# Two transformer blocks: ScalarE's weight split one tile earlier, and the attention's steps moved by a slot

### What is the reference?

```python
q, k, v, glu_in, gates = split(rms_norm(x, norm_mix_pre) @ w_in)      # 12 heads of 128 in 3 groups of dilation
s = einsum(q, k) * Dh ** -0.5 + bias                                  # per group, causal, dilated window
o, m, l = softmax parts of each group                                 # output, row max, denominator
w = l * exp(m - max(m over groups))
a = sum(w * o over groups) / sum(w over groups)                       # heads merged across the groups
c = silu(layer_norm(causal_depthwise_conv(c_val * sigmoid(c_gate))))  # 31 taps
g = sigmoid(gates + b_gate)
mixed = g_a * (a @ w_attn_out) + g_c * (c @ conv_pw)
```

### Which lines change?

On ScalarE the high part of piece n + 3 is made ahead of the removal of tile n rather than behind it, and the copy of the finished head (`attention_hi`), the turned probabilities and both exponentials stand in other slots or places. On VectorE the normalisation, the shift of the row maxima and the low part of the finished head (`attention_lo`) stand one slot later. TensorE's list is unchanged.

```diff
@@ -995,11 +995,16 @@
                                bias=vec("conv_ln_b_2", m)).then_inc(silu_ready, 1)
 
             for n in range(SLOTS):
+                w_to_hi("heads", 0, n + 3)
+                if head_at(n, 10) is not None:
+                    attention_hi(head_at(n, 10))
                 if n < 9 * HEADS and n % 9 in (3, 4, 5):
                     j, g = n // 9, n % 9 - 3
                     act.wait_ge(v_turned, NG * j + g + 1)
-                    act.activation(qkv[j % 2][:, g, :], ps[:, 1, :], ACT.Copy) \
-                       .then_inc(v_back, 1)
+                    act.activation(qkv[j % 2][:, g, :], ps[:, 1, :], ACT.Copy).then_inc(v_back, 1)
+                for t in range(4):
+                    if head_at(n, 6 + t) is not None:
+                        turned_probs(head_at(n, 6 + t), t)
                 if n in CONV_AT:
                     conv_out(CONV_AT[n])
                 if n == MEAN_AT + 3:
@@ -1009,8 +1014,8 @@
                 piece_used("heads", n)
                 if n < 9 * HEADS and n % NG:
                     act.activation(qkv[n // 9 % 2][:, n % 9, :].rearrange("p (r l) -> p r l", r=R),
-                                   tile_psum(TILE_BANKS[n % 3], False).rearrange("p (l r) -> p r l", r=R), ACT.Identity) \
-                       .then_inc(tile_read, 1)
+                                   tile_psum(TILE_BANKS[n % 3], False).rearrange("p (l r) -> p r l", r=R),
+                                   ACT.Identity).then_inc(tile_read, 1)
                 elif n < 9 * HEADS:
                     act.activation(qkv[n // 9 % 2][:, n % 9, :], tile_psum(TILE_BANKS[n % 3], False), ACT.Identity) \
                        .then_inc(tile_read, 1)
@@ -1019,19 +1024,12 @@
                     act.activation(gates2[:, t, :], tile_psum(TILE_BANKS[n % 3], False), ACT.Sigmoid,
                                    bias=vec("b_gate_2", t)) \
                        .then_inc(tile_read, 1)
-                w_to_hi("heads", 0, n + 3)
-                if head_at(n, 9) is not None:
-                    attention_hi(head_at(n, 9))
-                if head_at(n, 0) is not None:
-                    exps(head_at(n, 0), 0)
                 if head_at(n, 1) is not None:
-                    j = head_at(n, 1)
-                    exps(j, 1)
-                if head_at(n, 3) is not None:
-                    exp_shares(head_at(n, 3))
-                for t in range(4):
-                    if head_at(n, 5 + t) is not None:
-                        turned_probs(head_at(n, 5 + t), t)
+                    exps(head_at(n, 1), 0)
+                if head_at(n, 2) is not None:
+                    exps(head_at(n, 2), 1)
+                if head_at(n, 4) is not None:
+                    exp_shares(head_at(n, 4))
                 for m in CENTRED_AT.get(n, ()):
                     act.wait_ge(centred, m + 1)
                     square(SQ["ln"] + m, cin2[:, m, 0:SEQ], sq[:, m % 2, 0:SEQ])
@@ -1546,28 +1544,24 @@
             start_sum(SEQ)
             for n in range(SLOTS):
                 t = TAPS_TO[n]
-                if head_at(n, 4) is not None or head_at(n, 5) is not None:
-                    for t in range(TAPS_TO[n], min(TAPS_TO[n] + 2, TAPS_TO[n + 1])):
-                        tap(t)
-                    t = min(TAPS_TO[n] + 2, TAPS_TO[n + 1])
-                    if head_at(n, 4) is not None:
-                        share_factors(head_at(n, 4))
-                        normalised(head_at(n, 4), 0)
-                    else:
-                        normalised(head_at(n, 5), 1)
-                waits = any(head_at(n, off) is not None for off in (0, 1, 9))
+                if head_at(n, 6) is not None:
+                    normalised(head_at(n, 6), 1)
+                waits = any(head_at(n, off) is not None for off in (0, 1))
                 before_lo = TAPS_TO[n + 1] if waits else (TAPS_TO[n] + TAPS_TO[n + 1]) // 2
                 for tt in range(t, before_lo):
                     tap(tt)
                 w_to_lo("heads", 0, n + 3)
-                if head_at(n, 9) is not None:
-                    attention_lo(head_at(n, 9))
+                if head_at(n, 10) is not None:
+                    attention_lo(head_at(n, 10))
                 if head_at(n, 0) is not None:
                     nat_biased(head_at(n, 0))
                 if head_at(n, 1) is not None:
                     res_biased(head_at(n, 1))
-                if head_at(n, 3) is not None:
-                    shift(head_at(n, 3))
+                if head_at(n, 4) is not None:
+                    shift(head_at(n, 4))
+                if head_at(n, 5) is not None:
+                    share_factors(head_at(n, 5))
+                    normalised(head_at(n, 5), 0)
                 for tt in range(max(t, before_lo), TAPS_TO[n + 1]):
                     tap(tt)
                 if n in CONV_AT:
```

### Where does the old version spend its time?

How to read it: one execution, slowest core, us unless ns; L and a number is a source line. 1 busy time by engine, 2 the same in 40 slices (tenths; PEclk the granted TensorE clock), 3 DMA queues, 4 the chain that set the end, 5 groups by cost and what they waited for, 6 DMA issues and landing times.

```text
span 1649.6 us, 24134 instructions
## 1 busy us (share of the span) xinstructions
PE 1590.9 (96%) x9246; PEld 1408.3 (85%) x9246; DVE 1108.0 (67%) x1544; ACT 549.6 (33%) x742; POOL 34.3 (2%) x65
## 2 busy tenths in 40 slices
PE   8999999899999999989999999999998999999996
PEld 8999999899999988868887878877786788887885
DVE  5334456589888842277899998875556899887223
ACT  5123323342222232243333333556233322222231
POOL 1110000000000000000001001000000000000000
PEclk9999999899999999989999999999998999999998
DMA  4443212222323333323332222222322323332332
GB/s 168 122 122 96 93 52 90 64 90 90 89 89 91 96 95 114 102 70 93 98 90 83 77 84 84 80 75 82 97 90 63 100 92 102 91 100 89 113 104 76
DMA packets 43904, 152.51 MB, mean 92 GB/s; under 512 B 5850, under 2 KB 5862, under 8 KB 43840
## 3 DMA queue, kind: packets, MB, share of 16 engines
q1 hardware_dynamic: 41760, 147.26, 28.7%
q0 software_dynamic: 2080, 4.34, 1.1%
HBM read 149.44 MB, written 4.51 MB: 93 GB/s over the span
## 4 chain that ended last, share of the span: by engine, by line
PE 80%; DVE 14%; ACT 3%; DMA 1%; issue 1%; POOL 0%; DVEq 0%; SPq 0%; ACTq 0%
PE ps L464 77%; DVE work L1406 6%; DVE wlo L1088 2%; ACT whi L774 1%; DVE res L1150 1%; PE ps L562 1%; PE ps L651 1%; DVE tmp L1146 1%; PE ps L724 1%; DMA stats_dram<-head_stats 1%; DVE acc L1129 1%; ACT probs L973 0%; DMA raw<-w_dram 0%; DVE peaks L1450 0%; ACT L1019 0%
## 5 line engine op out<-in xcount | busy, mean ns | idle before, releaser
L464 PE MATMUL ps<-xh,whi 128*128 128x258 f32 (+2 forms) x2048 | 579.6, 331 | 16.2 <-DVE wlo L1088 8.9
L464 PE MATMUL ps<-xh,wlo 128*128 128x258 f32 (+2 forms) x2048 | 572.2, 328 | 0.0
L464 PE MATMUL ps<-xl,whi 128*128 128x258 f32 (+2 forms) x2048 | 571.8, 328 | 0.0
L1088 DVE TENSOR_TENSOR wlo<-raw,whi 128x1024 fp32r<-128x1024 f32 x272 | 331.9, 1220 | 167.2 <-ACT whi L774 166.6
L774 ACT ACTIVATE whi<-raw 128x1024 fp32r<-128x1024 f32 x272 | 287.0, 1058 | 438.4 <-DMA raw<-w_dram 438.2
L464 PEld LDWEIGHTS ps<-xh,whi 128*128 128x128 f32 x2048 | 347.8, 191 | 49.8 <-issue 17.2
L464 PEld LDWEIGHTS ps<-xh,wlo 128*128 128x128 f32 x2048 | 346.6, 190 | 33.8
L464 PEld LDWEIGHTS ps<-xl,whi 128*128 128x128 f32 x2048 | 347.2, 190 | 31.6 <-issue 0.5
L1406 DVE SCALAR_TENSOR_TENSOR work<-cin,vecs,work 128x512 f32<-128x512 f32 x240 | 180.2, 751 | 6.8
L464 PE MATMUL ps<-fh,whi 128*128 128x512 f32 x352 | 137.1, 390 | 2.3 <-DVE stage L1163 1.2
L464 PE MATMUL ps<-fl,whi 128*128 128x512 f32 x352 | 137.0, 389 | 0.0
(11 more groups left out here) (201 smaller groups left out, 1510.9 us busy)
## 6 DMA issues: line engine op xcount, KB each, us to landing
raw<-w_dram SPq DMA_DIRECT2D x272, 512.0 KB, 3.5
bias_copies_dram<-bias_rows_dram POOLq DMA_DIRECT2D x12, 192.0 KB, 3.8
res<-x_dram SPq DMA_DIRECT2D x8, 264.0 KB, 6.1
out_dram<-res SPq DMA_DIRECT2D x8, 256.0 KB, 2.1
dftp<-dftp_dram POOLq DMA_DIRECT2D x1, 550.7 KB, 4.6
bias<-bias_copies_dram POOLq DMA_DIRECT2D x4, 128.0 KB, 2.3
bias<-bias_copies_dram POOLq DMA_DIRECT2D x8, 64.0 KB, 2.5
vecs<-vec_dram SPq DMA_DIRECT2D x1, 364.0 KB, 8.2
```

Of the source, the lines that this page charges most:

```text
L464: last = pe.matmul(ps[:, bank, 0:b - a], w[:, slot, cols], xx[:, k, a:b], start=start and n == 0, stop=stop and n == 2)
L1088: dve.tensor_tensor(wlo[:, slot, :], raw[:, slot, :], whi[:, slot, :].bitcast(F32), ALU.subtract).then_inc(w_split, 1)
```

### What were the times without the change?

| what | before |
|---|---|
| median of the runs | 1652.35 us |
| profiled execution, its own time | 1651.44 us |
| its span | 1649.6 us |
| TensorE busy | 1590.9 us (96%) |
| VectorE busy | 1108.0 us (67%) |
| ScalarE busy | 549.6 us (33%) |
| mean granted TensorE clock | 0.984 |
| chain that ended last, by engine | PE 80%, DVE 14%, ACT 3% |
| one tap (L1406), mean of 240 | 751 ns |
| one weight split on VectorE (L1088), mean of 272 | 1220 ns |
| one high part on ScalarE (L774), mean of 272 | 1058 ns |

### Faster or slower?

The kernel now needs 0.77% more time.

The median went from 1652.43 us (four runs, one more than in the table of before) to 1665.55 us (1663.94 to 1666.68, four runs). The ratio is 1.0077, with a 95% interval of 1.0065 to 1.0089: 13.1 us slower.

What follows compares the result with a forecast made beforehand. TensorE was taken to bound the stage around the heads, with VectorE close behind. Adding 11 + 3 us and removing about 9 gave 5 us slower, 1657 us, 8 times in 10 between 1647 and 1665.

Steps and rivals of the forecast that it cites:

- the sign: Whole kernel: slower, chance 0.54, against 0.22 for within 0.2% and 0.24 for faster by over 0.2%.
- Three new stalls of 11 us at the residue scores: TensorE waits for attention_lo in heads 1, 2 and 3: about 5 us first, where VectorE lags, then 3 us each.
- Head 0's probabilities 3 us too late: The normalised probabilities of head 0 come some 3 us later than TensorE wants them.
- 9 us of old waits removed: TensorE loses three value-transpose waits, 6.4 us, blamed on ScalarE's exponentials of the shares, and 2.6 us for turned probabilities.
- the sum: Whole kernel: 11 + 3 us added, about 9 removed, so 5 us slower, 1657 us.
- a little clock: Stage around the heads: no order of steps can win more than 10.7 us plus this unsized clock gain.
- The strongest way to the other side: VectorE, freed of waits, runs ahead; new stalls shrink to 1 us each, giving 1646 us; faster had chance 0.24.
- its waits for the high part: VectorE's 34.0 us of these mostly go, but nearly all lie late in the stage, where VectorE is not the limit.

### Why the prediction had the sign and not the size

The forecast was 1657 us, 5 us slower, between 1647 and 1665; the kernel took 1665.55 us.

The main cause of the measured outcome is the one step `attention_lo` on VectorE, moved from slot 9 to slot 10. Moved alone in the kernel before, it made 1666.22 us out of 1653.07; put back in the kernel after, together with its partner on ScalarE (`attention_hi`), it made 1648.36 us. TensorE may not overwrite the PSUM bank of the finished head with the residue scores until VectorE has read it, and that read now stands behind the natural scores, a slot's taps and a weight split, while TensorE has one tile of 5.49 us in between. The Trainium skill, "PSUM — Partial Sum Buffer", section on bank collisions, asks for a semaphore by bank at such a place; the wait is needed, and only its place was to be chosen. No run here shows a collision.

Point by point:

- Three new stalls of 11 us at the residue scores: right. The trace has 4.3, 2.4 and 2.8 us of idle TensorE, 9.4 in all. VectorE did not lag at the first one, as the forecast had it: it waited for the natural scores each time (5.9 us in all), so both engines started at the same event.
- Head 0's probabilities 3 us too late: right, 3.2 us. A second wait of 1.2 us, for head 3's, was not forecast.
- 9 us of old waits removed: too much, and put down to the wrong step. The waits of the value transposes fell from 6.4 to 3.0 us and that for the turned probabilities by 2.0 us, 5.4 us in all. The forecast blamed the exponential of the shares for all three waits of the transposes; in the trace of before only one (1.79 us) stands behind it. The other two (2.93 and 1.67 us) stand behind the exponentials of the residue scores, which ScalarE could start only when it had waited 4.91 and 5.66 us for VectorE's row maxima. One of these is left (2.09 us); the other wait that is left (0.89 us) is new in kind: ahead of it, in the chain that ended last, lie 4.94 us of transfer and 1.06 us of high part. The first of the old waits, on ScalarE and on TensorE:

```profile
878.12 0.51 ACT L973 ACTIVATE probs<-probs,head_stats 128x256 f32<-128x256 f32 x1 [4.91 <-DVE head_stats L1482]
...
882.25 0.63 PE L682 MATMUL ps<-ident,qkv 128*128 128x128 f32 x4 [2.93 <-ACT qkv L1001]
```

- The step that failed is the sum, which had no term for the clock: it allowed for "a little clock" in what could be won, and then counted stalls as idle time alone. With the same instructions TensorE was busy 346.23 us in the stage instead of 339.48. These 6.7 us are the missing term. With the 3.6 us that were counted as removed and stayed they make 10.3 us; the new stalls came out 0.2 us smaller than forecast, and 1.5 us came back behind the stage, which leaves the miss of 8.6 us. About 5 us of the 6.7 lie behind the three new stalls, where TensorE is busy for 10 us at a granted clock of 0.83 each time (an estimate: three times 0.17 of 10 us). The kernel before had shown this price: behind its wait of 2.93 us the clock was 0.83 as well. After (length, busy time of PE, PEld, DVE, ACT, POOL, clock, DMA):

```profile
940.00:950.00 10.00, 10.00 (x47) 8.77 (x48) 6.61 (x9) 1.23 (x3) 0.00 (x0) 0.83 0.00 1
1005.00:1015.00 10.00, 10.00 (x48) 8.63 (x48) 7.11 (x9) 2.88 (x6) 0.00 (x0) 0.83 0.09 19
1069.00:1079.00 10.00, 10.00 (x46) 8.50 (x46) 7.48 (x10) 4.30 (x9) 0.00 (x0) 0.83 0.01 2
```

Before:

```profile
882.00:892.00 10.00, 9.75 (x40) 7.97 (x41) 9.68 (x15) 4.83 (x9) 2.87 (x5) 0.83 0.25 57
```

- The strongest way to the other side, VectorE freed of its waits and running ahead, did not come: its waits for the high part, which were to go for the most part, only fell from 34.0 to 27.3 us, and it got new ones of 5.9 us for the natural and 9.0 us for the residue scores. A VectorE that waits for TensorE's scores can't run ahead of them.
- The rest of the change is sound. With the finished head's two steps left in slot 9, the kernel takes 1648.36 us, 4.7 us less than before. Its gain is in part the old waits that went: in the stage TensorE is idle 8.9 us instead of 10.7. With the high part ahead alone the kernel took 1651.56 us, 1.5 us less than before; with it put back behind the removal, and all else as after, 1683.17 us. So in the new order, with `attention_lo` late, the early high part is worth 17.6 us; what it is worth with `attention_lo` back in slot 9 was not run.

### What carries over to other kernels?

When a step moves later in one engine's list, look for what it frees, not only for what it makes: `attention_lo` fed nothing urgent, but it held a PSUM bank, and its delay became TensorE's. Compare, in one slot, the work put ahead of the release (8.9 us here) with the work the waiting engine has until then (5.49 us): the difference is a stall that no run-ahead can remove when both start at the same event. Then price the stall with the slower matmuls behind it, as rows of the kernel before show them (here 1.7 us of clock behind a wait of 2.93 us), and not with its idle time alone. And a change of several moves is best split into its parts, because a gain of 4.7 us and a loss of 17 us looked here like one loss of 13.

### What did the runs show of the hardware that was not expected?

A stall is dearer than its idle time, and not by a fixed amount. Behind a stall of 3.24 us, ahead of the transposes of head 0's probabilities, ten matmuls in a row of the kernel after took 0.63 us each instead of 0.39; the granted clock there shows mostly the lower of the two levels, 1.2 GHz of 2.4. Window from 901 to 907 us of the kernel after (length, busy time of PE, PEld, DVE, ACT, POOL, clock, DMA):

```profile
901.00:907.00 6.00, 6.00 (x19) 4.83 (x19) 5.79 (x11) 0.78 (x2) 0.00 (x0) 0.55 0.00 0
```

The kernel with the finished head's steps put back has the same stall at the same place, 3.2 us, and the full clock behind it:

```profile
898.00:901.00 3.00, 0.01 (x1) 0.00 (x0) 2.83 (x10) 1.06 (x1) 0.00 (x0) 1.00 0.12 48
901.00:907.00 6.00, 5.79 (x30) 4.95 (x31) 5.79 (x12) 1.09 (x2) 0.00 (x0) 1.00 0.20 61
```

By the chain, the twelve matmuls behind that stall took 5.04 us in the one and 2.77 us in the other. The same stall cost 2.3 us more in one execution than in the other. The Trainium skill, "TensorE: Matmul & The Clock Gate", Part 1, says that the low clock is the default which activity lifts, and that the number of slow matmuls varies from run to run for one kernel. The first agrees with the 0.55 behind 3.2 us of idleness; the second isn't tested here, since the 0.55 and the 1.00 come from one execution each of two kernels. The length of the stall alone did not decide: behind the shorter stalls of 2.4 and 2.8 us at the residue scores the clock did fall, to 0.83 over 10 us, so a limit such as "stalls of over 3 us" is not borne out. What made the difference between the two executions was not tried.
